# Attention probabilities divided before their turn, and the value product written in turned form

**Profile.** How to read it: one execution, slowest core, us unless ns; L and a number is a source line. 1 busy time by engine, 2 the same in 40 slices (tenths; PEclk the granted TensorE clock), 3 DMA queues, 4 the chain that set the end, 5 groups by cost and what they waited for, 6 DMA issues and landing times.

```text
span 732.5 us, 7928 instructions; the slowest of 8 cores (728.6 to 732.5 us)
## 1 busy us (share of the span) xinstructions
PE 704.0 (96%) x2977; PEld 513.4 (70%) x2977; DVE 418.2 (57%) x627; ACT 242.1 (33%) x305; POOL 240.9 (33%) x104
## 2 busy tenths in 40 slices
PE   4899999999999999999999999999999999999995
PEld 2588888888888888888888656776776645566663
DVE  4686546446455451122116476789952487788894
ACT  2622222222222212222213244334122334755664
POOL 2265544544444444434443453425432000000000
PEclk9999999999999999999999999999999999999998
DMA  8343223223223233332333444442767399999992
GB/s 260 119 144 116 86 87 115 86 87 108 93 88 90 82 98 91 92 107 80 96 99 101 130 143 149 167 145 87 230 171 229 92 305 328 344 314 343 334 324 100
DMA packets 33078, 114.69 MB, mean 157 GB/s; under 512 B 4352, under 2 KB 4960, under 8 KB 33040
## 3 DMA queue, kind: packets, MB, share of 16 engines
q1 hardware_dynamic: 31040, 111.05, 47.6%
q10 hardware_dynamic: 2000, 3.13, 1.4%
HBM read 112.56 MB, written 1.70 MB: 156 GB/s over the span
## 4 chain that ended last, share of the span: by engine, by line
PE 80%; DMA 8%; DVE 7%; ACT 1%; issue 1%; SPq 0%; DVEq 0%; ACTq 0%
PE bank L593 78%; DMA raw<-f 5%; DMA raw<-mix 2%; DMA xT<-x 1%; DVE A L1376 1%; DVE hL L1050 1%; DVE sqsum L1056 1%; PE bank L659 1%; ACT wH L888 1%; DVE osHL L1076 0%; PE norm_bank L593 0%; DVE wL L1043 0%; SPq L564 0%; DVE hH L1049 0%; PE bank L809 0%
## 5 line engine op out<-in xcount | busy, mean ns | idle before, releaser
L587 POOL TENSOR_TENSOR wL<-raw,wH 128x1024 fp32r<-128x1024 f32 (+1 forms) x100 | 240.7, 2411 | 316.1 <-ACT wH L888 316.1
L888 ACT ACTIVATE wH<-raw 128x1024 fp32r<-128x1024 f32 (+1 forms) x168 | 174.2, 1045 | 241.1 <-PE bank L593 134.2
L593 PE MATMUL bank<-hH,wH 128*128 128x512 f32 (+1 forms) x472 | 190.9, 404 | 11.0 <-DVE hL L1050 10.8
L593 PE MATMUL bank<-hL,wH 128*128 128x512 f32 (+1 forms) x472 | 186.4, 395 | 0.0
L593 PE MATMUL bank<-hH,wL 128*128 128x512 f32 (+1 forms) x472 | 182.9, 393 | 0.0
L593 PEld LDWEIGHTS bank<-hH,wH 128*128 128x128 f32 x472 | 89.7, 190 | 36.8 <-DVE hL L1050 13.6
L593 PEld LDWEIGHTS bank<-hL,wH 128*128 128x128 f32 x472 | 89.9, 191 | 21.8 <-issue 1.5
L593 PEld LDWEIGHTS bank<-hH,wL 128*128 128x128 f32 x472 | 89.2, 189 | 21.2
L1043 DVE TENSOR_TENSOR wL<-raw,wH 128x1024 fp32r<-128x1024 f32 x68 | 81.2, 1222 | 16.2 <-ACT wH L888 15.0
L593 PE MATMUL bank<-wH,hO 128*96 128x512 f32 x204 | 70.5, 427 | 0.3 <-DVE wL L1043 0.2
L593 PE MATMUL bank<-hidH,wH 128*128 128x512 f32 x176 | 69.5, 395 | 0.0
(11 more groups left out here) (237 smaller groups left out, 678.4 us busy)
## 6 DMA issues: line engine op xcount, KB each, us to landing
raw<-mix SPq DMA_DIRECT2D x75, 512.0 KB, 5.7
raw<-f SPq DMA_DIRECT2D x66, 512.0 KB, 17.5
raw<-f1i SPq DMA_DIRECT2D x44, 512.0 KB, 3.3
raw<-f1o SPq DMA_DIRECT2D x16, 448.0 KB, 3.3
raw<-f1o SPq DMA_DIRECT2D x8, 512.0 KB, 3.5
xT<-x SPq DMA_DIRECT2D x4, 512.0 KB, 9.8
tab<-table ACTq DMA_DIRECT2D x1, 626.5 KB, 8.5
state_s<-state ACTq DMA_DIRECT2D x1, 512.0 KB, 11.1
```

What stands on the lines that cost most here:

```text
L587: pool.tensor_tensor(low[:, 0:n], raw[RAW_SLOT[u][0]][:, 0:n], high[:, 0:n].bitcast(F32), ALU.subtract).then_inc(s_low_pool, 1)
L593: return pe.matmul(out, lhsT, rhs, start=start, stop=stop, skip_group_check=True)
L888: act.activation(wH[s][:, 0:n], raw[RAW_SLOT[u][0]][:, 0:n], ACT.Copy).then_inc(s_wH, 1)
```

**Starting point.**

| what | before |
|---|---|
| measured time, median of 3 | 736.11 us |
| time of the profiled execution | 734.33 us |
| its span on the slowest core | 732.5 us |
| TensorE busy | 704.0 us (96%) |
| VectorE busy | 418.2 us (57%) |
| ScalarE busy | 242.1 us (33%) |
| 460 to 480 us: TensorE / VectorE busy of 20 us | 20.00 / 15.76 |
| 480 to 500 us | 20.00 / 17.48 |
| 500 to 520 us | 19.77 / 17.44 |
| granted clock, 460 to 520 us | 1.00 |
| DMA share 560 to 580 / 600 to 620 us | 0.30 / 0.99 |

**Reference program.**

```python
def sink_softmax(s, sinks):
    sk = sinks.astype(jnp.float32).reshape(SWA_KV_HEADS, SWA_GROUP)[:, :, None, None]
    m = jnp.maximum(jnp.max(s, axis=-1, keepdims=True), sk)
    p = jnp.exp(s - m)
    return p / (jnp.sum(p, axis=-1, keepdims=True) + jnp.exp(sk - m))
...
    s = jnp.einsum('bcqkgd,bcjkd->bckgqj', q, kb).astype(jnp.float32) * (SWA_HD ** -0.5)
    s = jnp.where(valid[None, :, None, None, None, :], s, -jnp.inf)
    p = sink_softmax(s, sinks)
    o = jnp.einsum('bckgqj,bcjkd->bcqkgd', p.astype(vb.dtype), vb).reshape(B, S, SWA_Q_W)
```

**Patch.** PN, a new step of VectorE ahead of PR, adds the sink's share to the sum, takes the reciprocal and multiplies all probabilities (128 rows by 2 x 192 or 2 x 160) with it; PR on TensorE waits for it (`s_pn`) and no longer for ScalarE (`s_pr`). In AV the values are the stationary operand, for both key heads at once, and the turned probabilities move (256 columns): two products instead of four. The output has head dimensions on partitions, as `osum` wants it; of the four blocks the two on the diagonal are copied into `osum`, and the rest is not read. OT and `otok` are gone. VectorE now also waits for its own last addition in each LV step.

```diff
-    u("GV0", ("PR", 0), ("GT", 0), "GR0.0", ("EX", 1), ("AV", 0), ("LA", 3), ("PT", 2), ("SC", 2), "GR0.1", ("DE", 3),
-      ("PR", 1), ("EX", 2), "GR0.2", ("OT", 0), ("SC", 3), ("KD", 3))
-    u("GV1", ("VT", 0), ("AV", 1), ("PR", 2), "GR0.3", ("EX", 3), ("PT", 3), ("OT", 1), "GR1.0", ("AV", 2), ("GP", 0),
-      ("PR", 3), ("SC", 4), "GR1.1", ("GE", 0), ("OT", 2), ("EX", 4))
-    u("GV2", ("VT", 1), ("AV", 3), ("SC", 5), ("PR", 4), "GR1.2", ("GX", 0), ("OT", 3), ("EX", 5), ("PS", 0), "GR1.3",
-      ("AV", 4), "GB0.0", ("PR", 5))
-    u("GV3", ("VT", 2), ("OT", 4), ("DG", 0), ("KT", 0), "GB0.1", ("AV", 5), ("TH", 0), ("LV", 0), "GB0.2", ("OT", 5), ("LV", 1),
+    u("GV0", ("PN", 0), ("PR", 0), ("GT", 0), "GR0.0", ("EX", 1), ("AV", 0), ("LA", 3), ("PT", 2), ("SC", 2), "GR0.1", ("DE", 3),
+      ("PN", 1), ("PR", 1), ("EX", 2), "GR0.2", ("SC", 3), ("KD", 3))
+    u("GV1", ("VT", 0), ("AV", 1), ("PN", 2), ("PR", 2), "GR0.3", ("EX", 3), ("PT", 3), "GR1.0", ("AV", 2), ("GP", 0),
+      ("PN", 3), ("PR", 3), ("SC", 4), "GR1.1", ("GE", 0), ("EX", 4))
+    u("GV2", ("VT", 1), ("AV", 3), ("SC", 5), ("PN", 4), ("PR", 4), "GR1.2", ("GX", 0), ("EX", 5), ("PS", 0), "GR1.3",
+      ("AV", 4), "GB0.0", ("PN", 5), ("PR", 5))
+    u("GV3", ("VT", 2), ("DG", 0), ("KT", 0), "GB0.1", ("AV", 5), ("TH", 0), ("LV", 0), "GB0.2", ("LV", 1),
...
                 elif kind == "PR":
 
                     keys, rest = attention_shape(name)
-                    pe.wait_ge(s_pr, name + 1)
+                    pe.wait_ge(s_pn, name + 1)
...
-                    for g in range(SKV):
-                        for i, n in enumerate((WIN, rest)):
-                            m = mm(out[:, g * SHD:(g + 1) * SHD], pts[0:n, name % 2, g, i, :],
-                                   v[i][0:n, g * SHD:(g + 1) * SHD], start=(i == 0), stop=(i == 1))
+                    turned = out[:, 0:SKV * P].rearrange("p (g q) -> p g q", g=SKV)
+                    for i, n in enumerate((WIN, rest)):
+                        m = mm(turned, v[i][0:n, :], pts[0:n, name % 2, :, i, :], start=(i == 0), stop=(i == 1))
                     m.then_inc(s_att, 1)
-                elif kind == "OT":
-
-                    pe.wait_ge(*emptied("AV", name))
-                    pe.transpose(bank_free(b)[:, 0:P], otok[:, :], ident).then_inc(s_att, 1)
...
+                elif kind == "PN":
+
+                    keys, _ = attention_shape(name)
+                    c = slice(2 * name, 2 * name + 2)
+                    dve.wait_ge(s_pr, name + 1)
+                    link(dve.tensor_tensor(rden, den[:, c], esum[:, c], ALU.add))
+                    link(dve.reciprocal(rden, rden))
+                    kept = probs[:, name % 2, :, 0:keys]
+                    dve.tensor_tensor(kept, kept, rden.unsqueeze(2).broadcast_to([P, SKV, keys]), ALU.mult
+                                      ).then_inc(s_pn, 1)
+                    dve.wait_ge(s_pn, name + 1)
...
                 elif kind == "AV":
-                    c = slice(2 * name, 2 * name + 2)
-                    link(dve.tensor_tensor(rden, den[:, c], esum[:, c], ALU.add))
-                    link(dve.reciprocal(rden, rden))
-                    empty(dve.tensor_tensor(otok[:, :].rearrange("p (g d) -> p g d", g=SKV),
-                                            out[:, 0:P].rearrange("p (g d) -> p g d", g=SKV),
-                                            rden.unsqueeze(2).broadcast_to([P, SKV, SHD]), ALU.mult), b)
-                elif kind == "OT":
                     if name < STEPS_O:
                         dst, t = osum[:, 2 * name:2 * name + 2, 0:OWN], OWN
                     else:
                         s = name - STEPS_O
                         dst, t = osum[:, 4 * s:4 * s + 4, OWN:NO], NS
-                    empty(copy(dst, out[:, 0:P].rearrange("p (j t) -> p j t", t=t)), b)
+                    turned = out[:, 0:SKV * P].rearrange("p (g j t) -> p g j t", g=SKV, t=t)
+                    copy(dst[0:SHD], turned[0:SHD, 0])
+                    empty(copy(dst[SHD:P], turned[SHD:P, 1]), b)
...
                     m.then_inc(s_A, 1)
+                    dve.wait_ge(s_A, name + 1)
```

More of the change, by code:

```diff
@@ L123 @@
 WINDOWED = ("SK", "SV")
-NO_BLOCK = ("RS", "SP", "LA", "DE", "KD", "EX", "GP", "GE", "GX", "OQ", "GN", "TH", "NM", "GO")
+NO_BLOCK = ("PN", "RS", "SP", "LA", "DE", "KD", "EX", "GP", "GE", "GX", "OQ", "GN", "TH", "NM", "GO")
 TWO_BLOCKS = ("VT", "OX")
@@ L336, in build @@
         alev = whole.place("alev", [P, NLV, NO // 2])
-        otok = whole.place("otok", [P, P])
         X, XSIZE = whole.at, KD * T * 4
@@ L486, in build @@
         s_pr = sem("s_pr")
+        s_pn = sem("s_pn")
         s_m = sem("s_m")
```

**Effect.** Run time went up by 3.8%.

| what | before | after |
|---|---|---|
| measured time, median of 5 | 735.83 us | 765.87 us |
| ratio of the times, 95% interval | | 1.0385 (1.037 to 1.040) |
| time of the profiled execution | 734.33 us | 765.87 us |
| its span on the slowest core | 732.5 us | 764.1 us |
| TensorE busy | 704.0 us | 710.6 us |

The change makes the kernel slower by 3.9%, about 28 us. TensorE has fewer instructions and yet 6.6 us more busy time, and VectorE's busy time hardly moved: the work is not what grew.

A forecast was written before the change was run, and what follows sets the result against it. TensorE was taken to bound the stage, 99% busy. Some 17 us of waits less 2.7 us saved gave 14 us net, with 1 to 2 us coming back: 749 us predicted, between 741 and 756 us.

The forecast's parts named there:

- What bounds the stage: Windowed attention, 460 to 520 us: TensorE bounds it, 99% busy; VectorE, 84% busy, lags by several microseconds at no cost.
- The saving: TensorE's value product: 1.35 us down to about 1.0 us per step, turn back of 0.1 us gone; 2.7 us over six steps.
- The waits: TensorE's turns of probabilities, six steps: VectorE's lag plus about 0.95 us of division per step becomes waiting, some 17 us together.
- The clock: TensorE in the stage, 460 to 520 us: granted clock 1.00 before the change; no loss from a lower clock was forecast.
- What comes back later: After step 4: some overlap of the stalls and VectorE's own shorter work take 1 to 2 us off the loss.
- The other side: At the turns: stalls let VectorE catch up, one lag paid once, about 5 us; 739 us; no separate chance given.

**Why the prediction was wrong in its size.**

The main cause of the measured outcome: the division was put on VectorE directly ahead of the turn (the transposes of the probabilities) on TensorE, so that TensorE stops at five of six turns for VectorE's lag (22.2 us in the trace of the slowest core, where it was 0.2 us before), and works on at a lower granted clock after stops (9.2 us, measured by filling them). With the division alone added to the old kernel, the time rose by 25.9 us; with the whole change but the division at earlier places in VectorE's list, it rose by 3.4 us instead of 28.6 us.

Point by point:

- **What bounds the stage.** The prediction said: TensorE does, and VectorE runs behind it at no cost as long as other products fill the gap. Right. It is why 0.95 us of division per step, on an engine with room to spare, could cost 28 us.
- **The saving.** Forecast 2.7 us, from a value product of four passes at the pace of a product of the same width, and no turn back. The four passes took 1.16 us and not 1.0 us, so the trace gives 1.7 us. The new product without any division ran 2.9 us faster than the old kernel, with VectorE relieved as well. A small term, off by 1 us.
- **The waits.** At the six turns in order, forecast and trace: 2.1 and 5.35 us; 3 and 3.51; 2 and 2.20; 5 to 7 and 7.54; 3 to 5 and 3.60; 0.5 and none. The way of counting held: VectorE's list between TensorE's last hand-over and the division, less what TensorE has to do meanwhile. The sum was 17 us and is 22.2 us. More than half of the gap is the first turn, where an addition of two columns took 1.53 us and the multiplication 2.46 us while GpSimd ran a 4.65 us pair of operations; the forecast had them at 0.95 us together with the reciprocal. Such long instances already stood in VectorE's timeline of the kernel before (2.36 us for a two-column operation at 456.17 us), and the forecast counted only the one that lay inside the 5.8 us of gate differences ahead of the fourth turn.
- **The clock: the step that failed.** The prediction added up idle time and took TensorE's work after a wait at its old durations. It is not so: four transposes took 1.12 us behind a wait and 0.60 us without, and six busy stretches behind the waits had a granted clock of 0.50 to 0.91. When the waits were filled with products whose results are thrown away, the clock stayed at 1.00, and the time fell from 764.7 to 755.5 us, with no useful work taken away. This term of 9 us (11 us by the estimate from the slowest core's trace) is larger than the 5 us by which the waits were short. It alone carries the time out of the predicted range of 741 to 756 us: the forecast of 749 us and these 9 us are 758 us, while the waits' 5 us and the saving's 1 us alone would have left it at 755 us. All three together make 764 us.
- **What comes back later.** The prediction let 1 to 2 us return. On the slowest core the stage grew by 31.9 us, and the part of the kernel behind it became 1.5 us shorter. Right in size; which of its reasons (overlap of the stalls, less work for VectorE) it was, no run shows.
- **The other side.** The prediction's rival was that the stalls let VectorE catch up, so that the lag is paid once. The trace refutes it: each stop is paid again. VectorE does catch up and stands idle (4.26 us ahead of the first division's list, 3.28 us ahead of the second's), but the next long stretch of its list stands behind a step that needs a new result of TensorE.

The Trainium skill, in "TensorE: Matmul & The Clock Gate", section "What's actually happening", says of the clock that "the default state is throttled, and activity releases the throttle". The traces agree as far as they go: the clock was 1.00 from 460 to 520 us in the kernel before, where TensorE never stood still for more than 0.23 us, 0.50 in a busy stretch after a stop of 7.54 us, and 1.00 again with the same stops filled.

**What to carry to other kernels.**

Before a step of a second engine is put between two steps of the engine that bounds the stage, count what stands ahead of it in that second engine's own list, not its duration: 0.95 us of work became 2 to 7.5 us of waiting. Place it earlier in that list, and leave other work of the bounding engine between it and its user; here that alone took 25 of 28.6 us away. Too early has its own price: at one of the early places VectorE itself stood 1.72 us for the exponentials that it was to divide, and a turn waited 1.77 us. And price stops of TensorE at more than their length: here some 20 us of stops cost another 9 us in slower products.

**What the runs showed of the hardware.**

The price of a stop does not follow its length. On the slowest core the stop of 2.20 us was followed by 4.00 us at a mean clock of 0.60, which is 1.6 us of lost clock by estimate (4.00 x 0.40), and that of 7.54 us by 4.60 us at 0.50 and 6.60 us at 0.91, 2.9 us lost. And a stop need not cost any clock: on core 0 of the same execution the 5.93 us behind a stop of 2.63 us ran at 1.00, and with the division alone in the old kernel the 8.21 us behind a stop of 3.07 us did so too. The 9 us are thus a sum over unequal stops, and no run here says beforehand which of them will cost.

VectorE operations with two SBUF inputs, even of two columns, can stretch while GpSimd works: 128x2 additions of 0.15 us took 1.53, 2.33 and 2.25 us, each beginning within a stretch of GpSimd's work. The Trainium skill, in "SBUF — State Buffer", section "SBUF: two separate sides", calls the port pair that the two engines share an exclusive lock: between a VectorE operation with two SBUF inputs and a GpSimd operation that reads SBUF, the one that starts first has it for the whole instruction, and the other one fully blocks. The traces agree in the lengths of these additions, which stay under the 2.4 us that a GpSimd operation takes on average. But not every such operation is held. From 503.17 us GpSimd's one operation is recorded with 4.34 us instead of 2.4 us, and the subtractions of VectorE that began in its first 1.5 us kept their 0.35 us; the addition behind them was held:

```profile
503.32 0.35 DVE L1337 TENSOR_TENSOR lev<-bo 128x192 f32<-128x192 f32 x1
```

No run here took GpSimd's work away, so the link is seen and not tested. It can still hold back a well-placed division: one of the three waits that remained in the kernel with early divisions had two such holds ahead of it.
